# Two groups of seven products down instead of five small groups in a feed-forward layer

**Profiler page.** One profiled execution on the slowest core, in us unless ns is written; L12 is line 12 of the kernel. 1 busy time (PEld: TensorE's weight loads), 2 busy tenths in 40 slices (PEclk: granted clock), 3 DMA queues, 4 the chain that ended last, 5 costly groups with the idle time before them and its releaser, 6 DMA issues. The chain is left out here.

```text
span 3535.0 us, 48831 instructions
## 1 busy us (share of the span) xinstructions
PE 3204.7 (91%) x17344; PEld 2560.2 (72%) x17344; DVE 2134.8 (60%) x2974; ACT 1322.7 (37%) x2043; POOL 1157.0 (33%) x1171
## 2 busy tenths in 40 slices
PE   6989779997979999999999598899998789999996
PEld 4877357775868888888887487677776678888884
DVE  4654357776544444454445665577774677777777
ACT  3422356664431211211212343366663433333332
POOL 1433235553110000000001433355551355565655
PEclk9999889999989999999999798899998899999998
DMA  6556710002321111111111554200004211111112
GB/s 234 194 183 234 301 65 31 22 30 106 120 66 48 36 40 37 36 37 46 36 36 60 207 191 160 72 32 31 19 30 149 84 45 54 53 50 53 53 50 113
DMA packets 194813, 304.38 MB, mean 86 GB/s; under 512 B 22950, under 2 KB 144814, under 8 KB 183430
## 3 DMA queue, kind: packets, MB, share of 16 engines
q1 hardware_dynamic: 192581, 302.04, 24.9%
q10 hardware_dynamic: 2113, 0.77, 0.1%
HBM read 234.58 MB, written 68.19 MB: 86 GB/s over the span
## 5 line engine op out<-in xcount | busy, mean ns | idle before, releaser
L129 PE MATMUL ff_dn<-ff_d_lo,ff_a_hi 128*128 128x512 f32 x792 | 317.3, 401 | 27.8 <-DVE ff_acc L2395 14.3
L131 PE MATMUL ff_dn<-ff_d_hi,ff_a_hi 128*128 128x512 f32 x792 | 310.1, 392 | 0.0
L130 PE MATMUL ff_dn<-ff_d_hi,ff_a_lo 128*128 128x512 f32 x792 | 309.8, 391 | 0.0
L1591 DVE TENSOR_REDUCE al_nmA<-al_S 128x1 f32<-128x1280 f32 x128 | 190.8, 1490 | 192.9 <-PE al_S L1492 192.3
L2245 POOL TENSOR_TENSOR ff_ms<-ff_ss,c_eps 128x1 f32<-128x1 f32 x10 | 7.8, 780 | 902.7 <-ACT ff_t_gate L2358 902.7
L2395 DVE TENSOR_TENSOR ff_acc<-ff_dn,ff_acc 128x512 f32<-128x512 f32 x220 | 150.8, 688 | 177.4 <-PE ff_dn L131 177.2
L2984 DVE TENSOR_TENSOR h_acc<-ff_dn,h_acc 128x512 f32<-128x512 f32 x336 | 224.7, 688 | 3.9 <-PE ff_dn L131 0.9
L129 PEld LDWEIGHTS ff_dn<-ff_d_lo,ff_a_hi 128*128 128x128 f32 x792 | 149.2, 188 | 84.5 <-issue 31.3
L1738 ACT ACTIVATE al_prC<-al_S,al_nmC 128x1280 f32<-128x1280 f32 x128 | 170.1, 1329 | 79.1 <-DVE al_nmC L1595 78.6
L1725 ACT ACTIVATE al_prA<-al_S,al_nmA 128x1280 f32<-128x1280 f32 x128 | 170.3, 1330 | 75.5 <-DVE al_nmA L1591 75.5
L129 PE MATMUL ff_z_gate<-h_hT,up_u_hi 128*128 128x512 f32 (+1 forms) x528 | 188.1, 356 | 8.9 <-DVEq L2364 8.9
(11 more groups left out here) (391 smaller groups left out, 8630.6 us busy)
## 6 DMA issues: line engine op xcount, KB each, us to landing
ac_m_wm<-in_w_mod_dram SPq DMA_DIRECT2D x24, 1024.0 KB, 9.1
up_u_raw<-in_w_up_dram SPq DMA_DIRECT2D x44, 512.0 KB, 3.9
ff_d_raw<-in_w_down_dram SPq DMA_DIRECT2D x44, 512.0 KB, 3.5
hT_d<-fr_hs SPq DMA_DIRECT2D x20, 1024.0 KB, 5.3
st_hs<-hT_d SPq DMA_DIRECT2D x20, 1024.0 KB, 6.8
kv_m_wm<-in_w_mod_dram SPq DMA_DIRECT2D x16, 1024.0 KB, 5.6
q_d<-fr_qs SPq DMA_DIRECT2D x18, 512.0 KB, 3.1
q_d<-fr_qs SPq DMA_DIRECT2D x36, 256.0 KB, 3.0
```

The source lines that it names most:

```text
L129: e.matmul(out, w[0], x[1], start=start, stop=False)
L130: e.matmul(out, w[1], x[0], start=False, stop=False)
L131: return e.matmul(out, w[0], x[0], start=False, stop=stop)
L1591: e.tensor_reduce(nmA[:, n % 2:n % 2 + 1], S[:, 0, 0:NK], AX, ALU.max, negate=True).then_inc(maxA, 1)
```

**Old kernel.**

| what | value |
|---|---|
| time, median of 3 runs | 3533.72 us (3529.45 to 3533.8) |
| profiled execution: time, span | 3536.79 us, 3535.0 us |
| TensorE matmuls busy, share of the span | 3204.7 us, 91% |
| VectorE | 2134.8 us, 60% |
| ScalarE | 1322.7 us, 37% |
| GpSimd | 1157.0 us, 33% |
| TensorE busy from 3100 to 3200 us, granted clock | 99.95 us, 1.00 |
| VectorE, ScalarE, GpSimd busy in the same 100 us | 69.95, 33.77, 59.71 us |

**Computes.**

```
D_FF = 2816; CONV_W = 3

def conv_ffn(h, w_up, w_conv, b_conv, w_down):
    z = dwconv(h @ w_up, w_conv, b_conv)     # h (1024, 1024), w_up (1024, 5632)
    g, val = jnp.split(z, 2, axis=-1)
    return (jax.nn.silu(g) * val) @ w_down   # w_down (2816, 1024)

# per layer:
fx = conv_ffn(modulate(rms_norm(x, g_pre_ffn), shift, scale), w_up, w_conv, b_conv, w_down)
x = x + gate * rms_norm(fx, g_post_ffn)
```

**Patch.** The table is changed and nothing else: products 0 to 6 now follow up 3 and products 7 to 13 follow up 5; in the last step it is 0 to 7 and 8 to 15. Nothing is set after up 2, up 4 and up 6. The late products 14 and 15 stay after up 0 of the next step.

```diff
-    AFTER = {2: (0, 3), 3: (3, 6), 4: (6, 9), 5: (9, 12), 6: (12, 14)}
-    AFTER_LAST = {2: (0, 4), 3: (4, 8), 4: (8, 12), 5: (12, 16), 6: (16, 16)}
+    AFTER = {3: (0, 7), 5: (7, 14)}
+    AFTER_LAST = {3: (0, 8), 5: (8, 16)}
```

**Forecast.** The prediction took TensorE as the limit in the steady steps. About +33 us from 20 steps and an estimated 4 us gain in the last step summed to +29 us: 3563 us, 3551 to 3573 in 8 of 10 cases.

**After the run.** Run time went up by 0.76%.

The kernel takes 3560.03 us after the change (median; 3557.13 to 3564.55) against 3533.76 us before in the same runs: 26.3 us more, ratio 1.0076 with a 95% interval of 1.0064 to 1.0089.

The account below looks back on a forecast made before the run.

Parts of the forecast that it names:

- lost cover in the steady steps: After up 6 and before up 3, products down leave the stretch beside the elementwise chain; about 1.65 us times 20 steps, +33 us.
- with 0.2 us to spare: Steady step before the change: 10.88 us of matmuls in 11.06 us after up 6 hide the elementwise chain.
- the chain gets shorter: Steady step: the gate's taps no longer wait while VectorE adds up two products down; about 0.4 us returns.
- up 3 starts 0.2 us after the copy: Steady step after the change: up 3 follows the z_gate copy by about 0.2 us, 11.35 us after up 6.
- the 33 forecast: Steady steps: about 1.65 us more for each of 20 steps, +33 us.
- one wait, in front of up 3: Steady step: TensorE stands before up 3 for the copy of z_gate, 1.8 us idle instead of 0.2.
- the last step ends earlier: Last step: value b can follow the taps, as up 5 stands ahead of the downs; a gain estimated at 4 us.
- the two terms: Steady steps lose +33 us and the last step gains an estimated 4 us; sum +29 us.
- The way to no loss: VectorE's split, placed earlier, meets less GpSimd work; chain 1.4 us a step shorter, 3535 us; faster 0.04, within 0.2% 0.04.

**Why the prediction was right.**

The forecast was 3563 us, slower by 29; measured were 3560.03 us, slower by 26.3, with an interval of 22.6 to 31.4 us.

The main cause, as forecast, is lost cover in the steady steps. (Up 0 to up 6 are the seven products up of a step; the products down multiply the tile of the step before.) In each step of layer 1's feed-forward TensorE has to wait for a chain on ScalarE and VectorE that begins when the seventh product up (up 6) is done: middle tap, two outer taps, silu, gate, split into high and low part, copy of z_gate. Before the change 48 matmuls of 0.227 us ran beside it and left 0.2 us of idle time; after it only 42 do, and the copy, which three products down used to cover, is covered no longer. A steady step grew from 30.24 to 31.66 us, and the steps together, between the first and the last copy, from 638.8 to 666.6 us, +27.8 us. Moving only the two products down that stood after up 6 gave +14.5 us in this stretch; moving only the three between up 2 and up 3 gave +13.6 us; and a kernel with seven products down in a row, but with both places filled, was no slower (ratio 1.0002, 0.9992 to 1.0011; +1.4 us in this stretch). In the changed kernel itself the 21 matmuls of a run of seven take 4.76 us, 0.227 us each. So it is where the products stand that costs, not how many stand together.

Point by point:

- The forecast called the chain hidden "with 0.2 us to spare". It was the other way round: the 48 matmuls ended 0.18 us before the low half of the gated tile was there, and TensorE stood still for these 0.18 us in each step. The sum was right all the same, since it counted them as idle time.
- That the chain gets shorter, but by less than the work beside it, was right. The term was put too small: the forecast gave back 0.4 us, as the gate's taps no longer wait for two sums; by the traces the copy ends 11.00 us behind up 6 (3114.14 - 3103.14) where it ended 11.56 us behind (3129.74 - 3118.18), so 0.56 us came back. The taps' earlier start is 0.34 us of it (1.83 us behind up 6 instead of 2.17). Most of the rest comes from the sums of the two late products, which stand between the taps and the product of gate and value: that product now starts 3.84 us after the taps do, where it took 4.08.
- That up 3 starts 0.2 us after the copy was also put a little high; it is 0.12 us. Up 3 began 11.12 us behind up 6 instead of 11.35, and a step cost about 1.42 us more, not 1.65. This is most of the difference in that term: 20 steps of 1.42 us are 28.4 us instead of the 33 forecast, and 27.8 were measured over the 21 steps between the copies, as the second and the last lose less.
- Where the time is lost was half right. The forecast had one wait, in front of up 3. There are two, 0.59 us in front of up 1, which by the program waits for the taps that still read its banks, and 0.86 us in front of up 3. The chain that ends at up 3 sets the sum, so the place of the first wait does not change it.
- That the last step ends earlier was right in the trace: from the last copy to the end of the span 69.8 us instead of 73.4, 3.6 us, where 4 had been estimated. With the last step's table alone changed, though, the time was the same (ratio 1.0001, 0.9992 to 1.0011), so the gain was not shown in the measured time. The reason was incomplete too: value b, the sum that needs up 5, came late not only for four products down ahead of up 5, but for a wait of 3.3 us for a free bank and for 2.9 us lost at a lowered clock (shown in the last section).
- That 29 us lies near 26.3 us is in part luck: the two terms as the traces have them, +27.8 and -3.6, make 24.2 us, and single runs of the kernel after lie from 3557.13 to 3564.55 us.
- The way to no loss was that the split on VectorE would meet less of GpSimd's work in its new place. It did not: it still took 2.18 us, with GpSimd busy through the whole of it. GpSimd's own work moved along with the chain.

The end times show how closely. GpSimd's low half of `w_down` (line 2682), in the step of the kernel before and in that of the kernel after:

```profile
3125.18 2.73 POOL L2682 TENSOR_TENSOR ff_d_lo<-ff_d_raw,ff_d_hi 128x1024 fp32r<-128x1024 f32 x1 [0.72 <-ACT ff_d_hi L2833]
```

```profile
3109.79 2.52 POOL L2682 TENSOR_TENSOR ff_d_lo<-ff_d_raw,ff_d_hi 128x1024 fp32r<-128x1024 f32 x1 [1.74 <-ACT ff_d_hi L2833]
```

It ends at 3127.91 and at 3112.31, and VectorE's split ends 1.08 us later in both, at 3128.99 and at 3113.39. In the 21 steps with such a split, in all six kernels measured, this distance is 1.07 to 1.10 us, and GpSimd's instruction ends 2.25 to 2.28 us after VectorE's product of gate and value, though its own length goes from 2.50 to 2.80 us. Both follow that product, so the end times are a fit and not a proof that one waits for the other. A split of the same size at the end of the phase, with GpSimd idle, takes 1.22 us instead of 2.18:

```profile
3517.92 1.22 DVE L3054 TENSOR_TENSOR ff_d_lo<-ff_d_raw,ff_d_hi 128x1024 fp32r<-128x1024 f32 x1
```

For that split the Trainium skill, "SBUF — State Buffer", section "🔬 SBUF: two separate sides", says that a VectorE instruction with two SBUF inputs and a GpSimd instruction that reads SBUF exclude each other from a shared pair of ports, and that the loser blocks. The end times fit this. That the split would be shorter in this chain without GpSimd's work is not shown, as no run here took that work away.

**What to carry to other kernels.**

When independent work is spread over a pipelined step, first mark the stretches in which the bound engine would wait for a chain that it has itself just started, and fill those; how the rest was grouped mattered little here (1.4 us of the stretch for a run of seven with both places filled). Here two products after one operation and three before another, 5 of 16, carried nearly 28 us. Measure such a chain from the operation that starts it to the one that needs its end, and set the work beside it against that length: before, 11.06 us up to the first product down that needs the low half, with 10.88 us of work, were hidden but for 0.18 us; after, 11.12 us up to up 3, with 9.52 us of work, left 1.6 us open.

**What the runs showed of the hardware.**

In the last step of the kernel before, TensorE was busy for only 0.86 of the 4 us from 3474 to 3478, and its granted clock then fell. It waited for a PSUM bank: the fourth product down behind up 4 needed the bank of the first, and VectorE added that one up only after the taps of the last step.

```profile
3478.04 0.79 PE L129 MATMUL ff_dn<-ff_d_lo,ff_a_hi 128*128 128x512 f32 x1 [3.17 <-DVE h_acc L2984]
```

Stretches of that kernel: busy us of each engine, granted clock, share of the DMA engines, GB/s.

```profile
3470.00:3474.00 4.00, 4.00 (x19) 3.32 (x18) 1.53 (x3) 0.40 (x1) 0.00 (x0) 1.00 0.00 0
3474.00:3478.00 4.00, 0.86 (x4) 0.38 (x2) 3.52 (x6) 1.62 (x3) 0.00 (x0) 0.90 0.00 0
3478.00:3482.00 4.00, 3.96 (x9) 3.14 (x10) 1.87 (x3) 0.05 (x1) 0.00 (x0) 0.50 0.02 4
3482.00:3486.00 4.00, 4.00 (x15) 3.21 (x14) 1.48 (x3) 0.74 (x1) 0.00 (x0) 0.75 0.00 0
```

The same part of the last step in the kernel after:

```profile
3506.00:3510.00 4.00, 3.52 (x16) 2.60 (x14) 3.51 (x5) 1.62 (x4) 0.00 (x0) 1.00 0.00 0
3510.00:3514.00 4.00, 2.56 (x11) 2.12 (x12) 3.91 (x7) 0.74 (x1) 0.00 (x0) 1.00 0.00 0
3514.00:3518.00 4.00, 3.89 (x18) 2.87 (x16) 3.96 (x7) 1.65 (x3) 0.00 (x0) 1.00 0.00 0
```

A granted clock of 0.50 is the lower level, 1.2 GHz, and 9 matmuls started in 4 us there instead of 19. This was not foreseen. Up 5 came so late in the last step before for both reasons: the matmul in front of the wait started at 3474.48, so the wait lost 3.3 us, and the 15 matmuls from 3478.04 to 3484.32 then took 6.28 us where the pace of 0.227 us makes 3.4. After the change TensorE's idle time in the last step is spread out, and the clock stays at 1.00, 2.4 GHz. The new waits of the steady steps, 0.59 and 0.86 us in each, did not lower it either: 1.00 in every stretch from 2900 to 3400 us. The Trainium skill, "TensorE: Matmul & The Clock Gate", section "What's actually happening", names these two levels, and the traces agree with them.

A wait also costs a little more than its length: after both new waits of a steady step the second matmul starts 0.32 to 0.33 us behind the first (3107.82 is followed by 3108.14), where 0.227 us is the pace. That is 0.1 us a wait. The changed kernel has two such waits in a step; the kernel before has one, the 0.18 us in front of product 0, with the same 0.33 us behind it (3129.24 to 3129.57).
